# Low halves of the layer weights: subtracted on DVE in program order, one slab ahead, instead of on Pool

**Profiler page.** One profiled execution on the slowest core, in us unless ns is written; L12 is line 12 of the kernel. 1 busy time (PEld: TensorE's weight loads), 2 busy tenths in 40 slices (PEclk: granted clock), 3 DMA queues, 4 the chain that ended last, 5 costly groups with the idle time before them and its releaser, 6 DMA issues.

```text
span 2219.4 us, 25589 instructions
## 1 busy us (share of the span) xinstructions
PE 1992.5 (90%) x10151; PEld 1621.2 (73%) x10151; DVE 1402.9 (63%) x1304; ACT 1125.2 (51%) x949; POOL 568.0 (26%) x200
## 2 busy tenths in 40 slices
PE   4897899969996698798986999999999999999993
PEld 0795676857884497585875888888888888888882
DVE  1567482541001457755445888888888888888884
ACT  2441124434431352113434777777777777777773
POOL 4361127847772362205860000000000000000000
PEclk9899899979998799999996999999999999999997
DMA  8353228534547343318535999999999999999991
GB/s 279 119 170 130 80 86 323 193 119 150 188 155 240 118 134 133 132 58 285 200 98 195 364 361 378 353 378 362 367 365 363 377 352 380 352 381 350 378 368 69
DMA packets 153048, 548.40 MB, mean 247 GB/s; under 512 B 18588, under 2 KB 21448, under 8 KB 109912
## 3 DMA queue, kind: packets, MB, share of 16 engines
q1 hardware_dynamic: 137136, 527.47, 64.6%
q10 hardware_dynamic: 15208, 17.11, 2.4%
q0 software_dynamic: 576, 2.10, 0.3%
HBM read 541.39 MB, written 5.24 MB: 246 GB/s over the span
## 4 chain that ended last, share of the span: by engine, by line
PE 77%; DVE 12%; issue 3%; ACTq 2%; DMA 2%; ACT 2%; POOL 1%; DVEq 0%; POOLq 0%
PE bank L648 75%; DVE work L1523 5%; ACTq L1164 2%; PE bank L652 2%; POOL wsplit L600 1%; DVE work L1618 1%; DMA ring<-in_w_ada_dram 1%; DMA brt<-in_b_router_dram 1%; ACT wsplit L1125 1%; DVE work L1533 0%; DVE work L1740 0%; DVE xs L1523 0%; DMA ring<-in_w_mg_dram 0%; DVE hT L1523 0%; DVE mod L1527 0%
## 5 line engine op out<-in xcount | busy, mean ns | idle before, releaser
L648 PE MATMUL bank<-wsplit,hT 128*128 128x512 f32 (+1 forms) x4320 | 1011.8, 391 | 8.2 <-ACT wsplit L1125 2.9
L648 PEld LDWEIGHTS bank<-wsplit,hT 128*128 128x128 f32 x4320 | 805.3, 189 | 177.3 <-POOL wsplit L600 4.4
L600 POOL TENSOR_TENSOR wsplit<-ring,wsplit 128x2048 fp32r<-128x2048 f32 (+1 forms) x120 | 548.3, 4589 | 593.1 <-ACT wsplit L1125 593.0
L648 PE MATMUL bank<-wsplit,act 128*128 128x512 f32 x2088 | 499.6, 397 | 8.4 <-DVEq L1570 6.3
L2055 DVE TENSOR_TENSOR wsplit<-ring,wsplit 128x2048 fp32r<-128x2048 f32 x192 | 439.0, 2291 | 89.7 <-ACT wsplit L1427 89.3
L648 PEld LDWEIGHTS bank<-wsplit,act 128*128 128x128 f32 x2088 | 395.6, 190 | 97.9 <-DVEq L1570 7.4
L1427 ACT ACTIVATE wsplit<-ring 128x2048 fp32r<-128x2048 f32 x192 | 368.2, 1919 | 148.9 <-PE bank L648 148.6
L2055 DVE TENSOR_TENSOR wsplit<-work,wsplit 128x2048 fp32r<-128x2048 f32 x144 | 329.9, 2291 | 50.8 <-ACT wsplit L1427 50.6
L1125 ACT ACTIVATE wsplit<-ring 128x2048 fp32r<-128x2048 f32 (+1 forms) x120 | 222.8, 1869 | 246.7 <-PE bank L648 206.1
L1427 ACT ACTIVATE wsplit<-work 128x2048 fp32r<-128x2048 f32 x144 | 276.2, 1919 | 105.1 <-PE bank L648 105.0
L613 POOL DMA_INDIRECT work<-expert_rows,row_no x4 | 4.1, 1037 | 1008.2 <-issue 1008.2
(11 more groups left out here) (236 smaller groups left out, 1021.5 us busy)
## 6 DMA issues: line engine op xcount, KB each, us to landing
ring<-in_w_e_dram SPq DMA_DIRECT2D x192, 1024.0 KB, 5.7
work<-in_w_e_dram SPq DMA_DIRECT2D x144, 1024.0 KB, 5.8
ring<-in_w_ada_dram SPq DMA_DIRECT2D x48, 1024.0 KB, 6.0
ring<-in_w_in_dram SPq DMA_DIRECT2D x40, 1024.0 KB, 5.2
ring<-in_w_d_dram SPq DMA_DIRECT2D x30, 1024.0 KB, 5.0
ring<-in_w_mg_dram SPq DMA_DIRECT2D x24, 1024.0 KB, 5.3
ring<-in_w_br_dram SPq DMA_DIRECT2D x12, 1024.0 KB, 5.0
ring<-in_w_o_dram SPq DMA_DIRECT2D x8, 1024.0 KB, 5.1
```

What stands on the lines that cost most here:

```text
L600: pool.tensor_tensor(w[:, 1], ring[:, n % RING, 0:kt, 0:width], w[:, 0].bitcast(F32), ALU.subtract) \
L648: return pe.matmul(o, a, b, start=start, stop=stop, skip_group_check=True, **kw)
```

**Starting point.**

| what | value |
|---|---|
| time, median of 3 (lowest to highest) | 2219.38 us (2215.21 to 2220.66) |
| profiled execution | 2221.21 us, span 2219.4 us |
| PE busy | 1992.5 us (90%) |
| DVE busy | 1402.9 us (63%) |
| ACT busy | 1125.2 us (51%) |
| POOL busy | 568.0 us (26%) |
| chain that ended last, by engine | PE 77%, DVE 12%, issue 3%, ACTq 2%, DMA 2%, ACT 2%, POOL 1% |
| POOL busy, 40 slices | 4361127847772362205860000000000000000000 |
| PE busy, 40 slices | 4897899969996698798986999999999999999993 |
| DVE busy, 40 slices | 1567482541001457755445888888888888888884 |

**Reference program.**

```python
for layer in range(DEPTH):                      # DEPTH = 2
    mod = c_act @ w_ada[layer] + b_ada[layer]
    sh1, sc1, gt1, sh2, sc2, gt2 = [m[:, None, :] for m in jnp.split(mod, 6, axis=-1)]
    h = _rms(x, g_mix[layer]) * (1 + sc1) + sh1
    x = x + gt1 * _token_mixers(h, w_in[layer], ...)
    h = _rms(x, g_ffn[layer]) * (1 + sc2) + sh2
    f = _swiglu(h, w1_d[j], w3_d[j], w2_d[j]) if layer % 2 == 0 else _moe(h, w_router[j], ...)
    x = x + gt2 * f

# in _token_mixers
proj = h @ w_in                                 # q, k, v, gates of the branches A, B, C
...                                             # convolutions, gated delta rule, mLSTM, GLA
merged = jax.nn.sigmoid(h @ w_mg[0] + b_mg[0]) * (branches[0] @ w_br[0])
for g in range(1, N_BRANCH):
    merged = merged + jax.nn.sigmoid(h @ w_mg[g] + b_mg[g]) * (branches[g] @ w_br[g])
return merged @ w_o
```

**Modification.** Pool's loop over the slabs is removed. DVE gets a helper, `lows_ahead(count)`, that makes the low halves of all slabs below `count` which it has not made yet. `job(key)` calls it for one slab beyond those that the job needs, and eight further calls stand ahead of waits of DVE for something else than a job. The semaphore that PE waits for, and that frees the ring's place, is now incremented by DVE. Buffers, loads, products and the expert part stay as they are.

```diff
-        out.append(freed if kind == "ada" else ("low_pool", made))
+        out.append(freed if kind == "ada" else ("low_ready", made))
...
-            for n, (key, (kt, width), _) in enumerate(plan.slabs):
-                if lows_by[n][0] != "low_pool":
-                    continue
-                pool.wait_ge(S("high_ready"), highs[n])
-                w = wsplit[:, (highs[n] - 1) % SPLITS, :, 0:kt, 0:width]
-                pool.tensor_tensor(w[:, 1], ring[:, n % RING, 0:kt, 0:width], w[:, 0].bitcast(F32), ALU.subtract) \
-                    .then_inc(S("low_pool"), 1)
...
+            lo = [0]
+
+            def lows_ahead(count):
+
+                while lo[0] < min(count, len(plan.slabs)):
+                    n = lo[0]
+                    lo[0] += 1
+                    if plan.slabs[n][0][0] == "ada":
+                        continue
+                    kt, width = plan.slabs[n][1]
+                    v.wait_ge(S("high_ready"), highs[n])
+                    w = wsplit[:, (highs[n] - 1) % SPLITS, :, 0:kt, 0:width]
+                    v.tensor_tensor(w[:, 1], ring[:, n % RING][:, 0:kt, 0:width], w[:, 0].bitcast(F32), ALU.subtract) \
+                        .then_inc(S("low_ready"), 1)
+
             def job(key):
+                lows_ahead(plan.need[key] + 1)
                 v.wait_ge(S("mm_done"), JOB[key] + 1)
                 return banks[WHERE[key][0]]
...
                 v.sem_inc(S("ss_ready"), 1)
+                lows_ahead(plan.need[("qkB", l, 1)])
                 v.wait_ge(S("lnss_ready"), l + 1)
...
+                lows_ahead(plan.need[("qkC", l, 1)])
                 v.wait_ge(S("fC_ready"), l + 1)
...
+                lows_ahead(plan.need[("vB", l, 1)])
                 v.wait_ge(S("glaexp_ready"), l + 1)
...
                     b = job(("KK", l, t))
+                    lows_ahead(plan.need[("vC", l, 1)])
                     v.wait_ge(S("decayA_ready"), l * 4 + 2 * t + 1)
...
+                lows_ahead(plan.need[("zC", l, 1)])
                 v.wait_ge(S("orstd_ready"), l + 1)
...
+                lows_ahead(plan.need[("mod", l, 5, 1)])
                 v.wait_ge(S("gate_rows_landed"), 32 * (l + 1))
...
                     g_low(len(widths) - 1)
+                    lows_ahead(plan.need[("ffn", l, "gT", len(widths) - 1, NT - 1)] + 3)
                     v.wait_ge(S("down_done"), 2 * len(widths))
```

More of the change, by code:

```diff
@@ L190, in low_makers @@
             made += 1
-        out.append(freed if kind == "ada" else ("low_pool", made))
+        out.append(freed if kind == "ada" else ("low_ready", made))
         w.append(made)
-    return out, {"low_pool": made}, w
+    return out, {"low_ready": made}, w
 SMALLS = 19 * 16
```

**Predicted.** The prediction took PE to bound the kernel in most of the first 1200 us. Its terms, -16 -13 -6 +16, summed to about -19 us, giving 2200 us, range 2172 to 2232.

**After the run.** Run time went up by 1.6%.

The changed kernel took 2253.30 us (2251.07 to 2255.16, 4 runs), the kernel before, on the same chip, 2217.30 us (2214.59 to 2220.66, 4 runs): a ratio of 1.0155, 95% interval 1.0133 to 1.0177. It is 36 us slower. The prediction was 2200 us.

A forecast was written before the change was run, and what follows sets the result against it.

The forecast's parts named there:

- The step that failed: Convolution stretch: low halves on DVE queued behind waits were priced at 2 us lost.
- Step 1: Most of the first 1200 us: PE bounds; the low halves' engine matters only where PE waits or DVE's chain is serial.
- Step 2: Chain through Pool's low halves, about three times a layer: each ready 2.3 us sooner, some 16 us gained, both layers.
- Step 3: DVE operations beside Pool's low halves are stretched, 13 us a layer; DVE's new low halves take back half: 13 us net.
- Step 4: Before the merging products: the ring freed sooner may gain 3 us a layer, 6 us.
- Step 5: Convolution stretch, two slabs: DVE 11.8 us against PE 11.7, so DVE as tight as PE; 7 us a layer lost.
- The rival that was named: Convolutions and merging products: low halves wait behind ACT and PE, 0.5 us a slab or more; 2245 us, chance 0.19.

**Why the prediction was wrong.**

**The main cause.** The low halves (the subtractions that moved from Pool to DVE) cost their time by their place in DVE's program and, but for some 6 us, not by their number. DVE runs in program order, so a low half placed behind a wait for another engine comes late though its input is ready, and a low half whose input isn't ready holds up all that stands behind it. On Pool, which had nothing else to do there, neither could happen. With four low halves a layer moved ahead of the wait behind which they stood, the time fell from 2253.3 to 2221.6 us; with the first merging slab's low half also moved, from before the modulation copies to right after the modulation additions, it fell to 2208.0 us, where the kernel before took 2216.6 on the same chip. The subtractions on DVE were the same 120 each time.

**The step that failed** is the price of this queueing. The prediction put low halves that stand behind waits at 2 us for the whole kernel; order alone, as just told, was worth 45.3 us.

**Step 1, "PE bounds the kernel in most of the first 1200 us", held in the dense part.** There PE is busy almost throughout in both kernels: from its first to its last product it took 192.2 us before and 192.2 after. DVE's 30 low halves there are free. In the mixers PE came to wait for DVE.

**Step 2, a low half ready 2.3 us sooner, held in the duration and failed in the time.** One takes 2.24 us on DVE on average, against 4.59 on Pool. The Trainium skill, page "GPSIMD Engine Reference", section "3.1 Elementwise — side-by-side cycle accounting", gives 4497 ns on GpSimd and 2293 ns on DVE for a float32 addition with 2048 elements; the traces agree, with 4589 and 2291 ns for the subtraction. But "sooner after its high half" took for granted that DVE is free when the high half comes. For the second slab of branch C's q and k weights the high half was there by 126.3 us and the low half began at 145.11 us. PE's waits for low halves in the first 1250 us rose from 3.1 us to 39.1 us, so no gain of 16 us was left in the changed kernel.

**Step 3, DVE operations are stretched beside Pool and emptying it gains 13 us, held in the mechanism.** DVE's busy time rose by 155.8 us though 265.3 us of subtractions were added. The changed kernel gained in three stretches (both layers together): 5.6 us from the first product of the decays, which ends the projections, to the scans, 9.7 us from the merging products to the feed-forward part, and 4.5 us over the starts of the two layers and the dense part. For the last of these a run shows that Pool was the cause: with 28 of the low halves back on Pool the two modulation operations there took 3.69 and 4.45 us again instead of 1.24, and the gain was gone (331.6 us against 325.4 without them and 329.9 before). In the other two, stretched operations on DVE, such as one of 3.50 us that became 0.69, and the faster low half work together, and no run separates them. Useless work put on Pool made the changed kernel 13.1 us later by the second layer's scans, but all of that before the decays; where its stretches can be compared, it took back 1 us or less of each of these gains. Its pieces on Pool were short, and DVE's operations on two SBUF tiles of 128 x 512 grew from 692 to 826 ns only, against 1701 ns beside the low halves, so it doesn't settle the matter.

The size of all gains together was overestimated. With both orders mended the three stretches are 18 us shorter than before (4.9, 8.9 and 4.2), where the prediction counted 35 for faster low halves, an empty Pool and a ring that is freed sooner.

**Step 4, the ring freed sooner before the merging products, 6 us gained, failed too.** The stretch from the scans into the merging products lost 13.8 us in both layers. `job` asks for one slab more than it needs, and there that slab was still being loaded: in the first layer DVE stood 5.38 us with a finished modulation piece behind it. With that one low half moved behind the modulation additions, the stretch took 259.4 us against 257.8 before, so nearly all of the loss was this, and no gain from the ring is seen.

**Step 5, the convolution stretch costs 7 us a layer because DVE becomes as tight as PE, named the right place and the wrong reason.** From the first product on h to the first product of the decays 18.0 and 17.7 us were lost, and 16.3 and 17.2 us of waits of PE for low halves stand there. The balance (11.8 us of DVE against 11.7 of PE for two slabs) was about right: in the changed kernel two convolutions and two low halves came every 12.3 us, and PE was busy for 37.87 of the 37.90 us from 100.00 us on. It misled all the same, since it compares sums: in the longest wait both engines were idle together, PE 9.48 us, DVE 4.76 of them waiting for ACT. With the order mended and the same work on DVE the stretch is 3.5 and 2.8 us longer than before, 6.4 us for both layers, against 14 forecast for balance alone.

**The rival that was named came true in its mechanism.** Low halves "behind waits for ACT and PE" was given as the way to the slower side, with 2245 us and a chance of 0.19; 2253.3 us were measured. The forecast failed where it priced this way: its term in the sum, 2 us, was a guess that no row carried. What was needed to price it was there. The changed program places the second low half of qkC and those of vB behind DVE's wait for a logarithm of ACT, and those of vC behind its wait for the GLA exponentials, and the trace of the kernel before shows DVE idle at these two waits for 4.8 and 2.8 us. Reading, for each new place, which wait stands ahead of it and when the input is ready would have shown both.

Not explained to the last: the two savings measured alone add to 42.4 us, together they gave 45.3 (31 and 8 against 44 us, if each is taken from its ratio to the kernel before on its own chip), and the intervals are wide enough for that. Of the 6.4 us left in the projection stretch no run tells whether it is DVE's work or more queueing.

**What to carry to other kernels.**

When helper work moves from an idle engine to a busy one that runs in program order, price its place and not its sum: for each item ask when its input is ready, which wait stands in front of it, and what stands behind it while it waits. Look for waits in which both engines are idle; that time is order, and a move by one wait can give it back, as it did with 29.4 of 35.7 us here. "One ahead" is right only where the next input is there: behind a load that is in flight it turns a helper into a block.

**What the runs showed of the hardware.**

A DVE operation with two SBUF operands that meets a low half on Pool can take about as long as that low half, however small it is. In the kernel before, 143 to 165 us:

```profile
146.27 4.53 DVE L1523 TENSOR_TENSOR scal<-scal 128x8 f32<-128x8 f32 x1
150.83 4.53 DVE L1660 SCALAR_TENSOR_TENSOR scal<-ssA,scal 128x8 f32<-128x8 f32 x1
155.39 0.17 DVE L1661 TENSOR_SCALAR scal<-scal 128x8 f32<-128x8 f32 x1
```

In the changed kernel the first two take 0.17 us each as well; a low half on Pool took 4.6 us. The groups of DVE in the kernel before, 0 to 1210 us, show which operations suffer:

```profile
L1523 DVE TENSOR_TENSOR work<-work 128x512 f32<-128x512 f32 x40 | 68.0, 1701 | 8.2 <-ACTq L1273 5.6 <-DVE scal L1523 0.5
L1523 DVE TENSOR_TENSOR work<-bank,work 128x512 f32<-128x512 f32 x80 | 55.3, 691 | 175.3 <-PE bank L648 152.2 <-ACTq L1298 11.5 <-ACTq L1319 7.5
```

With both operands in SBUF (`work`) the mean of 1701 ns fell to 692 ns with no low halves on Pool; with one of them in PSUM (`bank`) it was 691 ns and became 692. The Trainium skill, page "SBUF — State Buffer", section "SBUF: two separate sides", says that DVE and GpSimd share a pair of ports, which whichever starts first holds exclusively for its whole instruction, and that a DVE operation with two SBUF inputs takes part in this against a GpSimd operation that reads SBUF. The trace agrees, with 4.53 us for an operation of 0.17 beside low halves, which Pool reads from SBUF.

The waits also cost clock. In the changed kernel, granted clock (the third figure from the end) around PE's wait of 9.48 us:

```profile
100.00:137.90 37.90, 37.87 (x304) 37.70 (x304) 34.15 (x56) 14.38 (x15) 0.00 (x0) 0.96 0.48 167
137.90:147.40 9.50, 0.07 (x1) 0.00 (x0) 4.15 (x10) 5.30 (x4) 0.00 (x0) 0.64 0.00 0
147.40:151.10 3.70, 3.64 (x17) 3.65 (x18) 0.00 (x1) 0.60 (x1) 0.00 (x0) 0.54 0.63 209
```

After the idle time PE ran at 0.54 of full speed, nearly its lower level of 1.2 GHz, and the 16 products took 3.63 us, where a rate of 96 in 11.75 us, as the kernel with the four low halves moved has it from 127.40 us on at a granted clock of 1.00, makes 1.96: some 1.7 us on top of the wait.
